# A two-layer decoder trunk: high and low values of a head stacked in one stationary block

## The diff under test

The values are stored as four quarters of 64 columns: high of head 0, low of head 0, low of head 1, high of head 1. The first 128 columns are head 0's stationary block, the last 128 head 1's, the middle 128 hold both low parts. In the stacked steps (0, 1 and 3 to 6) a sum is two products instead of three: the head's block by the high and by the low probabilities. The head's own 64 rows then hold the high values' part, the other 64 rows the low values' part. ScalarE copies these other rows to `small`, VectorE adds `small` to `mix_lo` in the next step (after u = 1 and u = 2; behind step 1, ahead of the gate's statistics). Steps 2, 7 and 8 keep three products.

```diff
-        mv_hi = put("mv_hi", [P, MT, MEMPAIRS * P], F32R)
-        mv_lo = put("mv_lo", [P, MT, MEMPAIRS * P], F32R)
+        mv_cat = put("mv_cat", [P, MT, MEMPAIRS, 4 * HALF], F32R)
...
-        v_hi = put("v_hi", [P, 2, TT, P], F32R, A0 + 32 * K1)
-        v_lo = put("v_lo", [P, 2, TT, P], F32R, A0 + 36 * K1)
+        v_cat = put("v_cat", [P, 2, TT, 4 * HALF], F32R, A0 + 32 * K1)
+        small = put("small", [P, T], F32, A0 + 66 * K1)
...
+        def quarters(cat):
+            return cat.rearrange("p n (q d) -> p n q d", q=4)
+        def value_hi(cat):
+            return quarters(cat)[:, :, 0:4:3, :]
+        def value_lo(cat):
+            return quarters(cat)[:, :, 1:3, :]
+        def by_heads(bank):
+            return bank.rearrange("p (n h d) -> p n h d", h=2, d=HALF)
+        def mem_cat():
+            return mv_cat[:, :, :, :].rearrange("p m c x -> p (m c) x")
+        def stacked(s):
+            return not double(s) and s.base < 7
+        def stacked_at(s, head, off=0):
+            return (s if s.base < STEP_B else s.plus(-1)).at(head + 1 + off, 2)
...
+            def value_terms(cat, head, ph, pl, two):
+                both, low = cat[:, head * P:(head + 1) * P], cat[:, HALF:3 * HALF]
+                return [(both, ph), (both, pl)] + ([] if two else [(low, ph)])
...
-                        vh, vl = mv_hi[:, j, own], mv_lo[:, j, own]
-                        last = products(pv[head][:, :], [(vh, ph[:, head, j, :]), (vh, pl[:, head, j, :]), (vl, ph[:, head, j, :])],
+                        last = products(pv[head][:, :], value_terms(mv_cat[:, j, pair], head, ph[:, head, j, :], pl[:, head, j, :], False),
...
-                    if fox(s):
-                        vh, vl = v_hi[:, c, j], v_lo[:, c, j]
-                    else:
-                        vh, vl = mv_hi[:, j, c * P:(c + 1) * P], mv_lo[:, j, c * P:(c + 1) * P]
                     ph, pl = seen_places(s, head, j)
-                    last = products(pv[head][:, seen], [(vh, ph), (vh, pl), (vl, ph)], j == 0, j == tiles - 1)
+                    last = products(pv[head][:, seen], value_terms(v_cat[:, c, j] if fox(s) else mv_cat[:, j, c], head, ph, pl, stacked(s)),
+                                    j == 0, j == tiles - 1)
...
+                        if n >= 2 and stacked(Pos(STEP_FOX + n - 2)):
+                            pe.wait_ge(small_added, stacked_at(Pos(STEP_FOX + n - 2), 1))
                     elif n < 2:
                         pe.wait_ge(mix_ready, 2 * n + 2)
+                        pe.wait_ge(small_added, 2 * n + 2)
...
+                if stacked(s):
+                    wait(act, small_added, stacked_at(s, head, -2))
+                    act.copy(small[rows, :], pv[head][other_rows(head), :]).then_inc(small_ready, 1)
...
+                if stacked(s):
+                    dve.wait_ge(small_ready, stacked_at(s, head))
...
+            def add_small(s, head):
+                rows = slice(head * HALF, (head + 1) * HALF)
+                own = mix_lo[rows, step_tile(s), :]
+                dve.wait_ge(small_ready, stacked_at(s, head))
+                dve.wait_ge(mix_ready, s.at(head + 1, 2))
+                dve.tensor_tensor(own, own.bitcast(F32), small[rows, :], ALU.add).then_inc(small_added, 1)
...
+                    if u in (1, 2) and s.base in (STEP_A + 1, STEP_FOX + 1, STEP_FOX + 2, STEP_FOX + 3, STEP_FOX + 4):
+                        add_small(s.plus(-1), u - 1)
...
+            for head in range(2):
+                add_small(Pos(STEP_A + 1), head)
...
```

More of the change, by code:

```diff
@@ L336, in trunk_kernel @@
         bn_root = sem("bn_root")
+        small_ready, small_added = sem("small_ready"), sem("small_added")
         z_turned, z_out, z_gelu = sem("z_turned"), sem("z_out"), sem("z_gelu")
@@ L786, in attend_pair @@
                 ph, pl = double_places(pair)
-                own = slice(pair * P, (pair + 1) * P)
                 for head in range(2):
@@ L1291, in natural_values @@
                 act.wait_ge(w_used, B_MEM[0][2 + m] + 1)
-                act.copy(mv_hi[:, m], proj[G_MEM[0][2 + m] % 2][:, 0:M]).then_inc(mv_hi_ready, 1)
+                act.copy(value_hi(mv_cat[:, m]), by_heads(proj[G_MEM[0][2 + m] % 2][:, 0:M])).then_inc(mv_hi_ready, 1)
             def memory_values():
-                turned_hi(Pos(T_MV), mv_hi[:, :, :], tr[T_MV % 2][:, :].rearrange("p (m c) -> p m c", m=MT))
+                turned_hi(Pos(T_MV), value_hi(mem_cat()), by_heads(tr[T_MV % 2][:, :]))
             def memory_queries(b, g, c):
@@ L1401, in pair_step @@
                     act.wait_ge(vt_done, values.at(1))
-                    act.copy(v_hi[:, values.slot], values_bank(s)[:, :].rearrange("p (t c) -> p t c", t=TT)).then_inc(vt_hi, 1)
+                    act.copy(value_hi(v_cat[:, values.slot]), by_heads(values_bank(s)[:, :])).then_inc(vt_hi, 1)
             def squares(n, j, g):
@@ L1705, in natural_values @@
                 dve.wait_ge(mv_hi_ready, m + 1)
-                rest(mv_lo[:, m], proj[g % 2][:, 0:M], mv_hi[:, m]).then_inc(proj_free[g % 2], 1)
+                rest(value_lo(mv_cat[:, m]), by_heads(proj[g % 2][:, 0:M]), value_hi(mv_cat[:, m])).then_inc(proj_free[g % 2], 1)
             def memory_values():
-                turned_lo(Pos(T_MV), Pos(H_MV), mv_lo[:, :, :], mv_hi[:, :, :],
-                          tr[T_MV % 2][:, :].rearrange("p (m c) -> p m c", m=MT))
+                turned_lo(Pos(T_MV), Pos(H_MV), value_lo(mem_cat()), value_hi(mem_cat()), by_heads(tr[T_MV % 2][:, :]))
             def row_max(s, u):
@@ L1879, in pair_step @@
                     dve.wait_ge(vt_hi, values.at(1))
-                    rest(v_lo[:, values.slot], values_bank(s)[:, :].rearrange("p (t c) -> p t c", t=TT),
-                         v_hi[:, values.slot]).then_inc(vt_ready, 1)
+                    rest(value_lo(v_cat[:, values.slot]), by_heads(values_bank(s)[:, :]),
+                         value_hi(v_cat[:, values.slot])).then_inc(vt_ready, 1)
             def residual(n, b, g, j, first=True, target=None):
```

## What the kernel has to compute

```python
def fox_attention(q, k, v, logcum):      # 12 heads of 64, causal, 512 keys
    ...
        sc = sc + ci[..., None] - logcum[:, :, None, :]
        ...
        p = jax.nn.softmax(sc, axis=-1)
        return jnp.einsum('bhqk,bkhd->bqhd', p.astype(v.dtype), v)

def memory_attention(qm, mk, mv):        # 4 heads of 64, 256 memory tokens
    scale = 1.0 / math.sqrt(qm.shape[-1])
    sc = jnp.einsum('bshd,bmhd->bhsm', qm, mk).astype(jnp.float32) * scale
    p = jax.nn.softmax(sc, axis=-1)
    out = jnp.einsum('bhsm,bmhd->bshd', p.astype(mv.dtype), mv)
```

## Baseline

| What | Value |
|---|---|
| Time, median of 3 runs | 1149.09 us (1149.09 to 1149.47) |
| The profiled execution: its time, its span | 1149.07 us, 1147.3 us |
| TensorE matmul (PE) busy | 1133.8 us, 99% of the span |
| VectorE (DVE) busy, ScalarE (ACT) busy | 627.6 us (55%), 481.7 us (42%) |
| Granted clock of TensorE | 0.998 |
| 40 to 62 us (memory steps): PE, DVE, ACT busy | 22.00, 14.78, 11.10 us |
| 660 to 682 us (forgetting attention): PE, DVE, ACT busy | 21.94, 17.22, 12.04 us |
| Chain that ended last | PE 91%, DVE 4%, ACT 2% |

### Profiler output for the unedited kernel

One profiled execution on the slowest core, in us unless ns is written; L12 is line 12 of the kernel. 1 busy time (PEld: TensorE's weight loads), 2 busy tenths in 40 slices (PEclk: granted clock), 3 DMA queues, 4 the chain that ended last, 5 costly groups with the idle time before them and its releaser, 6 DMA issues.

```text
span 1147.3 us, 16304 instructions
## 1 busy us (share of the span) xinstructions
PE 1133.8 (99%) x5768; PEld 958.4 (84%) x5768; DVE 627.6 (55%) x1085; ACT 481.7 (42%) x832; POOL 123.1 (11%) x146
## 2 busy tenths in 40 slices
PE   9999999999999999999999999999999999999997
PEld 8888899888888888889778888799888888888886
DVE  6668667543323453456687787758444223444226
ACT  6556357333112433225755555637333112343120
POOL 1200073000000000233301101055000000000000
PEclk9999999999999999999999999999999999999999
DMA  9322323333333333333212212133333333233232
GB/s 365 97 74 91 129 74 111 92 95 107 92 94 94 105 92 100 102 95 90 56 44 68 55 55 74 38 110 97 88 99 103 92 104 92 81 105 94 92 114 88
DMA packets 164231, 110.37 MB, mean 96 GB/s; under 512 B 4690, under 2 KB 156242, under 8 KB 163668
## 3 DMA queue, kind: packets, MB, share of 16 engines
q1 hardware_dynamic: 163460, 106.28, 30.7%
q10 hardware_dynamic: 720, 3.41, 0.8%
HBM read 105.48 MB, written 4.19 MB: 96 GB/s over the span
## 4 chain that ended last, share of the span: by engine, by line
PE 91%; DVE 4%; ACT 2%; issue 1%; DMA 1%; SPq 0%; DVEq 0%; ACTq 0%
PE proj L615 72%; PE pv L615 3%; PE tr L615 3%; PE sc L615 2%; PE proj L1024 2%; PE sc L1024 2%; PE pv L1024 2%; PE tr L1024 2%; PE tr L666 1%; PE proj L710 1%; DVE w_lo L1652 1%; DVE sc L1721 1%; DMA w_raw<-in_mem_w_kv 1%; ACT w_hi L1242 1%; DVE probs L1740 1%
## 5 line engine op out<-in xcount | busy, mean ns | idle before, releaser
L1652 DVE TENSOR_TENSOR w_lo<-w_raw,w_hi 128x1024 fp32r<-128x1024 f32 (+1 forms) x165 | 206.0, 1249 | 148.6 <-ACT w_hi L1242 100.5
L615 PE MATMUL proj<-x_hi,w_hi 128*128 128x512 f32 (+1 forms) x728 | 284.1, 391 | 1.0 <-DVE w_lo L1652 0.5
L615 PE MATMUL proj<-x_hi,w_lo 128*128 128x512 f32 (+1 forms) x728 | 280.0, 385 | 0.0
L615 PE MATMUL proj<-x_lo,w_hi 128*128 128x512 f32 (+1 forms) x728 | 277.8, 385 | 0.0
L1242 ACT CAST w_hi<-w_raw 128x1024 fp32r<-128x1024 f32 x150 | 156.7, 1045 | 199.8 <-PE proj L615 194.3
L615 PEld LDWEIGHTS proj<-x_hi,w_lo 128*128 128x128 f32 x728 | 136.8, 188 | 27.7
L615 PEld LDWEIGHTS proj<-x_hi,w_hi 128*128 128x128 f32 x728 | 136.9, 188 | 27.3 <-DVE w_lo L1652 1.0
L615 PEld LDWEIGHTS proj<-x_lo,w_hi 128*128 128x128 f32 x728 | 135.9, 188 | 24.7
L615 PE MATMUL proj<-h_hi,w_hi 128*128 128x512 f32 (+1 forms) x384 | 146.3, 381 | 0.4 <-DVE w_lo L1652 0.4
L615 PE MATMUL proj<-h_hi,w_lo 128*128 128x512 f32 (+1 forms) x384 | 146.0, 380 | 0.0
L615 PE MATMUL proj<-h_lo,w_hi 128*128 128x512 f32 (+1 forms) x384 | 146.0, 380 | 0.0
(11 more groups left out here) (411 smaller groups left out, 1829.1 us busy)
## 6 DMA issues: line engine op xcount, KB each, us to landing
w_raw<-in_w_up SPq DMA_DIRECT2D x64, 512.0 KB, 4.0
w_raw<-in_w_down SPq DMA_DIRECT2D x64, 512.0 KB, 3.6
w_raw<-in_w_o SPq DMA_DIRECT2D x16, 512.0 KB, 3.7
w_raw<-in_a_w_in SPq DMA_DIRECT2D x12, 512.0 KB, 3.3
w_raw<-in_kv_w SPq DMA_DIRECT2D x12, 512.0 KB, 3.9
w_raw<-in_b_w_q SPq DMA_DIRECT2D x8, 512.0 KB, 3.7
w_raw<-in_mem_w_kv SPq DMA_DIRECT2D x5, 512.0 KB, 3.7
x<-in_x SPq DMA_DIRECT2D x4, 512.0 KB, 10.3
```

The costliest lines, as they stand in the source:

```text
L615: last = pe.matmul(target, lhs, rhs, start=start and n == 0, stop=stop and n == len(terms) - 1)
L1652: return dve.tensor_tensor(target, whole, hi.bitcast(F32), ALU.subtract)
```

## On the chip

Change in run time: +0.39%.

The changed kernel takes 1153.88 us (median of 6 runs, 1153.36 to 1154.52) against 1149.15 us before on the same chip (6 runs, 1149.01 to 1149.71): 4.7 us more. The ratio is 1.0039, 95% interval 1.0029 to 1.0049, so the change makes the kernel slower, by 0.4%.

What follows compares the result with a forecast made beforehand. TensorE was taken to set the pace where the change acts, busy 22.00 of 22.00 us over the memory steps. The terms 2.5 + 1.9 - 0.7 = 3.7 us saved gave about 1145.5 us, range 1142.7 to 1148.6.

Steps and rivals of the forecast that it cites:

- The dropped products: Forgetting-attention sums lose a third of twelve products, 0.63 of 1.88 us; memory heads save 0.48 us; 7.0 us off TensorE.
- The first head of each of the four attention steps: Head 0 there: dropped products only lengthen TensorE's wait before the last transposes, so nothing is counted, minus 2.5 us.
- The second head: Head 1 of the four forgetting-attention steps: no such wait behind it, its 4 x 0.63 us should carry into the next step.
- The two memory steps: Two steps of two heads, each head saving 0.48 us on TensorE: should keep most of their 1.9 us.
- The copies of ScalarE: Twelve, about 0.58 us each; head 0's delays the last turned probabilities by 0.58 us, about the slack they have.
- fall early in the next step, where VectorE still waits for scores: Twelve VectorE additions, about 0.69 us each, placed in the next step; 0.7 us taken off for copies and additions together.
- The way to the other side: VectorE's 1.4 us of additions per step enter the softmax chain; memory steps break even; about 1152 us; slower 0.07.

## Looking back

### Why the prediction was wrong

The main cause: the change put two VectorE additions of 0.68 and 1.08 us into each of four attention steps, ahead of the subtraction that makes the low part of a block of weights. VectorE works its instructions off in order, and that subtraction had no slack: in the kernel before it ended at 661.70 us and TensorE began the block at 661.75. About 1.3 us of each pair went through to TensorE, which waited 1.2 to 1.3 us for the block in each of the four steps, some 5 us in all, more than the products saved. With the additions left out the kernel took 1148.00 us, and with the same additions moved to the end of their own step 1149.23 us, against 1153.88 us for the change and 1149.15 and 1149.69 us for the kernel before (the first beside the change, the second beside the other runs).

The Trainium skill, page "TensorE: Matmul & The Clock Gate", section "Architectural detail: the array is 16× 32×32, not 1× 128×128", calls the queues of ScalarE and VectorE strict FIFO, that is, worked off in the order in which they were filled. The traces agree: before and after the change the weight subtraction started 0.75 us after ScalarE had written the high part that it needs (659.73 to 660.48 us, and 662.14 to 662.89 us), while VectorE worked off what stood ahead of it.

Step by step, what the prediction said and what the runs showed:

- The dropped products are 0.63 us of a head's weighted sum of 1.88 us in the forgetting attention, and 7.0 us in all: right. The sum of a head took 1.22 us after.
- The first head of each of the four attention steps saves nothing, since TensorE waits for the last softmax row of the step anyway: right. The way to the transposes of that row grew from 0.46 to 1.08 us.
- The second head keeps its 0.63 us: right without the extra work; with additions and copies left out a step is 0.62 us shorter. With the additions alone left out, the copies still there, it is 0.16 us shorter in the step that was read.
- The two memory steps keep most of their 1.9 us: wrong by half. In the run without additions and copies TensorE went from 0.13 us behind the kernel before (at that kernel's 37.68 us) to 0.80 us ahead (at its 79.42 us), a gain of 0.9 us: in each of the two steps TensorE now waited 0.24 us for the last softmax row, a wait that was not there before, and the step gained what one of its heads saved. In the changed kernel even that is lost. It is 0.56 us ahead at 79.42 us, since the additions in the second memory step made the last softmax row late (a wait of 0.62 us instead of 0.24), and 0.03 us ahead at 90.77 us, after a wait of 0.34 us for a weight block behind two more additions at 83.22 us (1.40 us together). With the additions moved, that last wait stayed, at 0.39 us.
- The copies of ScalarE fit about into slack: wrong in size, and no row had shown that slack. They cost 2.1 us, the difference between the runs with and without them, where 0.7 us had been put down for copies and additions together.
- The additions "fall early in the next step, where VectorE still waits for scores": this is the step that failed. The waiting was there (0.18 us ahead of one row maximum in the step read), but far smaller than 1.76 us of additions; behind them in VectorE's order came the weight subtraction, whose deadline the prediction had left out. The additions were also priced at 0.69 us each, and one of each pair took 1.08.
- The way to the other side, 1.4 us lost a step by the additions and about 1152 us, had the right engine and nearly the right size, in part by luck: it had the softmax chain as the way, and in the four attention steps the wait was for weights. Through the softmax chain the additions cost 0.4 us, in the second memory step.

About 0.35 us more is lost between 91 and 615 us, in small pieces at several places, where the change does nothing; the runs show no cause for it, and similar pieces appear in the other runs.

### What to carry to other kernels

Before work is given to an engine that looks half idle, read what stands behind that place in its order and when the bottleneck engine takes up the result. Here VectorE, 55% busy, handed over a result 0.05 us before TensorE used it, and the list of waits shows nothing of that: TensorE's wait there was 0.1 us, too short to be listed. Put such work behind the tightest hand-over, where what follows has slack; that alone took the kernel from 4.7 us above the kernel before to level with it (0.5 us below, within the interval). And a product taken off ahead of a point where the bottleneck engine waits for another engine saves nothing: of 7.0 us only 3.8 us were to be had.

### What the runs showed of the hardware that was not expected

In each of the four attention steps the second addition took 1.08 us where the first took 0.68. It starts while GpSimd copies rows of the queries. Timeline of GpSimd in the kernel before, then in the kernel after, where the second addition ran at 657.88 us:

```profile
656.36 1.28 POOL L2359 CAST qc<-qs 64x512 fp32r<-64x512 f32 x2 [15.64 <-ACT qs L1350]
```

```profile
657.81 1.63 POOL L2406 CAST qc<-qs 64x512 fp32r<-64x512 f32 x2 [15.68 <-ACT qs L1384]
```

The two copies took 1.28 us together before, and 1.29 us in the run with the additions moved, where no addition took longer than 0.69 us. So each held the other up, by 0.40 and 0.35 us. In the kernel before, a VectorE subtraction with one operand in PSUM ran at 656.43 us under the same copies (656.36 us) in its usual 0.69 us.

The Trainium skill, page "SBUF — State Buffer", section "Who interferes with whom", says that a VectorE instruction with two SBUF inputs contends with a GpSimd instruction that reads SBUF, and that one with at most one SBUF input, outside the modes that use both of VectorE's port pairs, does not. These traces agree, by the 0.40 us just told. The same page of the Trainium skill, section "Summary: rules for kernel authors", also has it that the second one to issue is blocked until the first finishes. The addition starts 0.07 us into a copy of 0.64 us, so by that it would be held for some 0.57 us, an estimate from the rows above; it was 0.40 us longer, so these traces do not bear that part out, and it was not tested.
